# One inference step of a hybrid decoder: step seams reordered, and the key searches placed by a table

## The chip, the cores and the metric

The kernel runs on one core of one Trainium2 chip. The metric is the device time of one execution in microseconds, the median over several runs. The core has a matrix engine (TensorE, PE), a vector engine (VectorE, DVE), an activation engine (ScalarE, ACT), a general engine (GpSimd, POOL) and a queue engine (SyncE, SP) that only issues transfers here. Each engine executes its own instructions in the order in which they are written, and waits on semaphores for the others.

## What is computed

A layer with three groups of heads, for 2048 new tokens (the prompt) and for 8 single tokens with a paged past (the sample). For the prompt:

```
z = split_proj(rms_norm(x, g_pre) @ w_in)              # 1024 -> 3400 columns
scores = sum_h w_idx[h] * relu(q_idx[h] . k_idx)       # 8 indexer heads, causal
sel = top 256 keys of each query by scores             # exact, ties by position
att = softmax(q . k[sel]) v[sel]                       # 8 query heads, 2 key heads, dim 64
conv = b * conv3(c * u)                                # short convolution
mo = softmax(q_mem . mem_k) mem_v                      # 4 heads, 256 memory tokens
o = concat(att*silu(g_att), conv*silu(g_conv), mo*silu(g_mem)) @ w_out
y = x + rms_norm(o, g_post)
```

The selection is done as a mask: attention runs over all keys of the causal prefix, with a bias of -1e30 on the keys that were not selected.

## The kernel before

The prompt is cut into 16 tiles of 128 queries. Tile j sees `width(j)` = 128 (j + 1) keys. There are three stages, one after the other. Stage A projects all tiles (queries, keys, values, convolution), writes transposed copies to memory, and makes the masks of tiles 2 to 7. Stage B, which the change is about, goes over the tiles. Stage C does the sample. Stage B takes the trace from about 764 to 2319 us.

A step of stage B for tile j has these parts, in the order in which TensorE meets them:

- the gates: 8 blocks of 8 matrix products (`gate_block`, L1350) with the tile's normalised input `m.xt2`, and, interleaved with them, the indexer products of the tile two ahead (`index_pair`, L1339), whose results ScalarE rectifies (L1081) and VectorE accumulates (L1157);
- the memory scores M (L1416), which need the gates' last bank copied by ScalarE (`m.qm`, L1097, L1098), and their exponentials (L1103);
- the attention scores of head 0 (`scores_of`, L1363), the transposes (L1373) and value products (L1381) of the memory heads;
- the heads loop. For head h TensorE issues the scores of a later head (one ahead where the tile is wider than 1024 keys, otherwise two), waits for the exponential of head h, and then takes the head in chunks of 512 keys: the transposes of a chunk, then the value products of the chunk before;
- the normalised attention is transposed and gated, and the output projection (`project_out`, L1392) runs over all 16 products.

In the heads loop VectorE adds the mask to the scores and takes the maximum (`mask`, L1192, in pieces of at most 1024 keys; the last small one, L1197, releases the exponential). ScalarE takes the exponential (L1111) and copies each chunk of transposes from PSUM (`take_group`, L1055). Two PSUM slots of 1024 columns hold scores (`m.score2`), two hold transposes (`m.turn`). Who uses which slot, and what frees it, follows from the list that `plan()` writes in program order.

The 256th largest score of each query is searched bit by bit. The first 15 bits (`HIGH`) are VectorE's: each is a count over the whole width (L1171) and two tiny instructions. The last 16 (`LOW`) are ScalarE's: each is a pass over the width (L283) and two tiny instructions (L285, L286), in `refine`. `select_keys` turns the threshold into a mask. In the kernel before, the tile two ahead has its high bits in step j, the tile one ahead its low bits, and its mask is made at the end of the step.

SP loads `m.xt2` (which shares its place with half of `m.qa`), then the queries `m.qa` for the attention, after the gates have read `m.xt2`; it also stores y.

## Time and profile before

| | |
|---|---|
| median of 3 runs | 2569.94 us (2567.52 to 2579.17) |
| the profiled execution | 2576.68 us, its span 2574.9 us |
| TensorE matrix products | 2195.9 us busy, 85% of the span |
| VectorE, ScalarE | 1408.6 us (55%), 1177.4 us (46%) |
| mean granted TensorE clock | 0.868 |

The busy time of TensorE counts modelled ends of pipelined instructions. A granted clock of 1.00 is 2.4 GHz, 0.50 is 1.2 GHz. Both levels occur in stage B, and a mean between them says how long each lasted.

### The profile page before, as it was taken

The page shows a single profiled execution, that of the slowest core. Times are in us where ns is not written, and L with a number is a line of the kernel's source. Part 1 is how long each engine was busy: PE and PEld are TensorE (multiplying, and loading weights), DVE is VectorE, ACT ScalarE, POOL GpSimd, SP SyncE. Part 2 cuts the span into 40 slices and gives each one's busy share as a digit, 9 for nine tenths or more (in the row PEclk, how much of TensorE's full clock was granted, in tenths as well). Part 3 has the DMA queues.
Part 4 walks back from the last instruction along what each step waited for, and adds up shares of the span by engine and source line. Part 5 has one row for each costly group of instructions (what it writes and reads, how often), then busy time and mean ns, then how long its engine had stood idle before and what let it go on. Part 6 is the DMA issues. An engine that isn't in the chain of part 4 may idle for free.

```text
span 2574.9 us, 33463 instructions
## 1 busy us (share of the span) xinstructions
PE 2195.9 (85%) x12592; PEld 1728.9 (67%) x12592; DVE 1408.6 (55%) x3246; ACT 1177.4 (46%) x2401; POOL 134.0 (5%) x174
## 2 busy tenths in 40 slices
PE   7999899989968888898888888888878788897864
PEld 4777767667746666676676666666667668677762
DVE  2336767668421111145587777778786842434580
ACT  1112567676601122242375756667677658333000
POOL 0000000000000000000000000000000010101004
PEclk9999999999967788888898979888998889888556
DMA  7122122111123111121010110101010110114001
GB/s 267 67 82 69 65 76 69 64 65 58 57 75 115 45 46 46 61 63 56 11 58 26 35 52 11 50 11 50 11 33 11 33 44 9 44 66 140 1 1 34
DMA packets 60161, 140.05 MB, mean 54 GB/s; under 512 B 14096, under 2 KB 28344, under 8 KB 58976
## 3 DMA queue, kind: packets, MB, share of 16 engines
q1 hardware_dynamic: 57824, 127.43, 14.8%
q0 software_dynamic: 2176, 10.49, 1.2%
q8 instruction: 100, 1.64, 0.3%
q14 instruction: 61, 0.50, 0.1%
HBM read 97.92 MB, written 39.98 MB: 54 GB/s over the span
## 4 chain that ended last, share of the span: by engine, by line
PE 59%; DVE 15%; ACT 14%; issue 6%; DMA 4%; SPq 1%; POOL 1%; PEld 1%; DVEq 0%; POOLq 0%; ACTq 0%
PE psum L802 10%; PE psum L1381 8%; PE psum L1350 8%; PE psum L841 7%; PE psum L1392 7%; PE psum L1373 5%; ACT sb_lowj L283 4%; PE psum L1363 4%; PE psum L1339 2%; ACT sb_ptb L1055 2%; DVE sb_junk L1171 2%; DVE sb_sc L1157 2%; ACT sb_elow L283 2%; DMA sb_x<-in_x_prompt 1%; DMA sb_qa<-qt_s 1%
## 5 line engine op out<-in xcount | busy, mean ns | idle before, releaser
L1381 PE MATMUL psum<-sb_v,sb_ptb 128*128 128x64 f32 x2176 | 314.6, 290 | 32.3 <-ACT sb_ptb L1055 31.7
L802 PE MATMUL psum<-sb_w,sb_xt 128*128 128x512 f32 (+5 forms) x1088 | 335.7, 464 | 0.5 <-DVE sb_xt L538 0.5
L1381 PEld LDWEIGHTS psum<-sb_v,sb_ptb 128*128 128x128 f32 x2176 | 298.7, 211 | 51.3 <-ACT sb_ptb L1055 50.6
L1055 ACT ACTIVATE sb_ptb<-psum 128x512 f32<-128x512 f32 (+3 forms) x352 | 187.0, 534 | 225.4 <-PE psum L1373 224.9
L1373 PE MATMUL psum<-sb_con,sb_p 128*128 128x128 f32 x1280 | 234.7, 311 | 48.6 <-ACT sb_p L1111 27.3
L1350 PEld LDWEIGHTS psum<-sb_qa,sb_w 128*128 128x128 f32 x2048 | 247.8, 196 | 38.4 <-issue 26.0
L1350 PE MATMUL psum<-sb_qa,sb_w 128*128 128x128 f32 x2048 | 251.4, 280 | 25.7 <-DMA sb_w<-in_w_in 24.5
L1392 PE MATMUL psum<-sb_wo,sb_mix 128*128 128x512 f32 x512 | 256.2, 664 | 13.4 <-DVEq L1307 13.4
L802 PEld LDWEIGHTS psum<-sb_w,sb_xt 128*128 128x128 f32 (+1 forms) x1088 | 181.5, 187 | 126.7 <-issue 114.2
L841 PE MATMUL psum<-sb_xt,sb_w 128*128 128x128 f32 x2048 | 237.3, 275 | 0.0
L1363 PE MATMUL psum<-sb_ks,sb_qa 128*128 128x512 f32 (+3 forms) x640 | 190.3, 434 | 54.8 <-DMA sb_qa<-qt_s 31.2
L841 PEld LDWEIGHTS psum<-sb_xt,sb_w 128*128 128x128 f32 x2048 | 234.3, 192 | 1.1
L1171 DVE TENSOR_SCALAR_CACHE_REDUCE sb_junk<-sb_sc,sb_l_c 128x1152 bf16<-128x1152 f32 (+7 forms) x120 | 225.1, 1876 | 1.3
L1373 PEld LDWEIGHTS psum<-sb_con,sb_p 128*128 128x128 f32 x1280 | 173.8, 168 | 71.8 <-ACT sb_p L1111 45.8
L283 ACT ACTIVATE sb_lowj<-sb_sc,sb_l_ncand,sb_l_scl 128x1152 bf16<-128x1152 f32 (+7 forms) x128 | 219.4, 1714 | 1.1
L1392 PEld LDWEIGHTS psum<-sb_wo,sb_mix 128*128 128x128 f32 x512 | 108.4, 215 | 153.8 <-issue 134.6
L1192 DVE CUSTOM_DVE_ANT_0 sb_p<-psum,sb_bias 128x1024 f32<-128x1024 f32 (+7 forms) x128 | 126.5, 989 | 143.1 <-PE psum L1363 98.4
L1363 PEld LDWEIGHTS psum<-sb_ks,sb_qa 128*128 128x128 f32 x640 | 130.4, 224 | 91.9 <-DMA sb_qa<-qt_s 34.4
L1081 ACT ACTIVATE sb_r<-psum 128x512 f32<-128x512 f32 (+3 forms) x224 | 116.8, 551 | 117.3 <-PE psum L1339 71.2
L1339 PE MATMUL psum<-sb_ks,sb_qi 128*128 128x512 f32 (+3 forms) x448 | 130.2, 418 | 42.7 <-ACT sb_r L1081 40.1
L1157 DVE SCALAR_TENSOR_TENSOR sb_sc<-sb_r,sb_widx,sb_sc 128x512 f32<-128x512 f32 (+3 forms) x196 | 136.0, 694 | 54.1 <-ACT sb_r L1081 40.7
L1111 ACT ACTIVATE sb_p<-sb_p,sb_nmax 128x128 f32<-128x128 f32 (+15 forms) x128 | 153.2, 1197 | 12.9 <-DVE sb_nmax L1197 12.8
(395 smaller groups left out, 2658.3 us busy)
## 6 DMA issues: line engine op xcount, KB each, us to landing
qt_s<-sb_qt SPq DMA_DIRECT2D x32, 512.0 KB, 3.0
sb_x<-in_x_prompt SPq DMA_DIRECT2D x16, 512.0 KB, 4.8
xt_s<-sb_xt SPq DMA_DIRECT2D x16, 512.0 KB, 2.6
sb_qa<-xt_s SPq DMA_DIRECT2D x16, 512.0 KB, 3.2
sb_qa<-qt_s SPq DMA_DIRECT2D x16, 512.0 KB, 3.5
sb_qa<-qt_s SPq DMA_DIRECT2D x32, 256.0 KB, 4.8
sb_xres<-in_x_prompt SPq DMA_DIRECT2D x16, 512.0 KB, 4.8
out_y_prompt<-sb_y SPq DMA_DIRECT2D x16, 512.0 KB, 3.0
```

The source lines that it names most:

```text
L283: return act.activation(junk, sc, ACT.Sign, bias=f.ncand[:, p], scale=f.scl[:, p], accum_out=f.tally[:])
L802: mm = pe.matmul(out, m.xt[:, p, k, 0:n], m.w1[:, k, lo:hi], start=(k == 0), stop=(k == KD - 1))
L841: mm = pe.matmul(m.pc[bank][:, j * P:(j + 1) * P], m.w1[:, k, lo:lo + P], m.xt[:, p, k, :], start=(k == 0), stop=(k == KD - 1))
L1055: act.activation(m.ptb[:, g, 0:cols], m.turn[slot][:, 0:cols], ACT.Copy).then_inc(s.t_act, 1)
L1157: ins = dve.scalar_tensor_tensor(out=out, in0=r, scalar=wi, in1=out, op0=ALU.mult, op1=ALU.add)
L1171: return dve.tensor_scalar(m.junk[:, 0:w], m.sc[i % 3][:, 0:w], f.c[:, i % 2:i % 2 + 1], 0.0, ALU.is_ge, ALU.add, accum_out=f.cnt[:])
L1339: mm = pe.matmul(m.score(slot)[:, e, 0:c[1]], m.qi[:, x, 2 * hp + e, :], m.ks[:, 0, c[0]:c[0] + c[1]], start=(x == 0), stop=(x == 1))
L1350: mm = pe.matmul(m.turn[slot][:, (b % 4) * P:(b % 4 + 1) * P], m.w2[:, k, b * P:(b + 1) * P], m.xt2[:, k, :], start=(k == 0), stop=(k == K ...
L1363: mm = pe.matmul(m.score2(slot)[:, lo:lo + n], m.qa[:, x, h, :], m.ks[:, kv, c[0] + lo:c[0] + lo + n], start=(x == 0), stop=(x == 1))
L1373: mm = pe.transpose(m.turn[slot][:, x * P:(x + 1) * P], src[:, lo + x * P:lo + (x + 1) * P], ident)
L1381: mm = pe.matmul(o, m.ptb[:, g, x * P:(x + 1) * P], v, start=st, stop=sp)
L1392: mm = pe.matmul(m.ybank[:, 512 * x:512 * x + 512], m.mix[:, k, :], m.wo[:, k, 512 * x:512 * x + 512], start=(k == first), stop=(k == last))
```

## The change

The tables, cut to two lines each. A key is the step; the first text is for the heads loop, the second for the tail behind it. `B9 4` is four high bits of tile 9, `X9` hands the search to ScalarE, `S8` makes the mask of tile 8. `LOW_AT` has the low bits.

```diff
+XT_APART = 8
+INDEX_AT = {-1: 8, 0: 9, 2: 10, 4: 11, 6: 12, 7: 13, 9: 14, 10: 15}
+SEARCH_AT = {
...
+    8: ("B12 9", "X12, S11"), 9: ("B13 8", "B13 4"), 10: ("B13 3, X13, S12", "B14 4"),
+LOW_AT = {
...
+    7: ("11 3", "11 6"), 8: ("11 7", "12 2"), 9: ("12 9", "12 5"), 10: ("13 3", "13 5"), 11: ("13 8", "14 3"),
```

On TensorE, the tail of step j holds the gates and memory scores of tile j + 1, then the output projection of tile j, with the indexer products of some tile (by `INDEX_AT`, in units of 1024 keys) between them, and the first scores of tile j + 1.

```diff
+    def tail(j):
+        products(j, -1)
+        if j + 1 < NT:
+            pe.wait_ge(s.xt2_ld, 16 * (j + 2))
+        for b in range(8):
+            if j + 1 < NT:
+                gate_block(j + 1, b)
+            products(j, b)
+        if j + 1 < NT:
+            memory(j + 1)
+        if j >= 0:
+            pe.wait_ge(s.att, j + 1)
+            turn_group(("ta", j), m.att, 0, 4)
...
+            project_out(j, 1, 8)
+            project_out(j, 0, 12)
+        if j + 1 < NT:
+            pe.wait_ge(s.qa_ld, 48 * (j + 2))
+            scores_of(j + 1, 0)
```

On ScalarE, the projection's result is now copied to SBUF before it is squared, and in the heads loop the exponential of the next head stands behind the first chunk's copy; the low bits stand behind the last chunk's.

```diff
         for h in range(NH):
-            w = width(j)
-            act.wait_ge(s.nb, NH * j + h + 1)
-            act.activation(m.p[:, h % 2, 0:w], m.p[:, h % 2, 0:w], ACT.Exp, bias=m.nmax[:, h:h + 1], scale=SCALE,
-                           accum_out=m.l[:, h:h + 1]).then_inc(s.exp, 1)
-            q = refine(u, q)
-            for n, c in enumerate(chunks(w, 512)):
+            for n, c in enumerate(chunks(width(j), 512)):
                 take_group(("t", j, h, c))
-                if n < 2:
-                    q = refine(u, q)
...
+                if n == 0 and h + 1 < NH:
+                    exponential(j, h + 1)
+            for t in low_portion(j, 0, h):
+                refine(t)
+        tail(j)
```

On VectorE, the pieces of `mask` for the next head are called by `ahead()`, around the instructions of a bit; before, the count stood first and the pieces of the same head followed.

```diff
+            if kind == "B":
...
+                ahead()
...
+                ch.inc(dve.tensor_scalar(junk, sc, f.c[:, p], 0.0, ALU.is_ge, ALU.add, accum_out=f.cnt[:]))
+                ahead()
+                ch.wait()
+                ch.inc(dve.tensor_scalar(f.g[:], f.cnt[:], f.k[:, p], powers[:, it:it + 1], ALU.is_lt, ALU.mult))
+                ahead()
```

For the transfers, `m.xt2` has a place of its own for tiles up to 8 (the upper half of `m.p[:, 0]`), so that `m.qa` can be loaded as soon as the last scores are out; from tile 9 on it still shares `m.qa`. The masks of tiles 8 to 14 go through memory (`m.stage`, `io.bias_s`), like those of tiles 2 to 7.

```diff
+    def load_xt2(j):
+        if j > XT_APART:
+            sp.wait_ge(s.s_last, j)
+        elif j >= 1:
+            sp.wait_ge(s.z2_done, 2 * j)
```

What stands in a row at the places that the prediction speaks of, first before and then with the change. On TensorE, the seam between tiles 1 and 2 (`sb_wo,sb_mix` is the output projection, `sb_w` the gates, `sb_mkt,sb_qm` the memory scores, `sb_ks,sb_qa` attention scores, `sb_con` transposes). Before:

```order
L1381 MATMUL psum<-sb_v,sb_ptb 128x64 x4
L1373 MATMUL psum<-sb_con,sb_p 128x128 x4
L1392 MATMUL psum<-sb_wo,sb_mix 128x512 x16
L1350 MATMUL psum<-sb_qa,sb_w 128x128 x64
L1416 MATMUL psum<-sb_mkt,sb_qm 128x256 x4
L1363 MATMUL psum<-sb_ks,sb_qa 128x384 x4
L1373 MATMUL psum<-sb_con,sb_p 128x128 x8
L1381 MATMUL psum<-sb_mkv,sb_ptb 128x64 x8
```

And with the change:

```order
L1567 MATMUL psum<-sb_v,sb_ptb 128x64 x4
L1536 MATMUL psum<-sb_p,sb_w 128x128 x64
L1582 MATMUL psum<-sb_mkt,sb_qm 128x256 x4
L1559 MATMUL psum<-sb_con,sb_p 128x128 x4
L1591 MATMUL psum<-sb_wo,sb_mix 128x512 x16
L1549 MATMUL psum<-sb_ks,sb_qa 128x384 x2
L1559 MATMUL psum<-sb_con,sb_p 128x128 x8
L1549 MATMUL psum<-sb_ks,sb_qa 128x384 x2
L1567 MATMUL psum<-sb_mkv,sb_ptb 128x64 x8
```

The gates and memory scores have moved from behind the projection to between the last value products and the transposes of the attention.

On ScalarE, one head of tile 9, which has 1280 keys in chunks of 512, 512 and 256 (`sb_p,sb_l<-sb_p,sb_nmax` is the exponential, `sb_ptb<-psum` the copy of a chunk, `sb_lowj` a low bit's pass). Before:

```order
L1111 ACTIVATE sb_p,sb_l<-sb_p,sb_nmax 128x1280
L283 ACTIVATE sb_lowj,sb_l_tally<-sb_sc,sb_l_ncand,sb_l_scl 128x1408
L1055 ACTIVATE sb_ptb<-psum 128x512
L285 ACTIVATE sb_l_way<-sb_l_tally,sb_l_thr 128x1
L1055 ACTIVATE sb_ptb<-psum 128x512
L286 ACTIVATE sb_l_ncand<-sb_l_way,sb_l_ncand,sb_l_step 128x1
L1055 ACTIVATE sb_ptb<-psum 128x256
```

And with the change:

```order
L1178 ACTIVATE sb_ptb<-psum 128x512
L1197 ACTIVATE sb_p,sb_l<-sb_p,sb_nmax 128x1280
L1178 ACTIVATE sb_ptb<-psum 128x512
L1178 ACTIVATE sb_ptb<-psum 128x256
L297 ACTIVATE sb_l_way<-sb_l_tally,sb_l_thr 128x1
L298 ACTIVATE sb_l_ncand<-sb_l_way,sb_l_ncand,sb_l_step 128x1
L295 ACTIVATE sb_lowj,sb_l_tally<-sb_sc,sb_l_ncand,sb_l_scl 128x1664
```

The exponential, which is now that of the next head, stands between the copies of the first and the second chunk of this head.

On VectorE, one head of the same tile (`sb_p,sb_mx<-psum,sb_bias` is a piece of the mask, `sb_nmax` the last instruction before the exponential, the wide `sb_l_cnt<-sb_sc` a count of a high bit). Before:

```order
L1171 TENSOR_SCALAR sb_junk,sb_l_cnt<-sb_sc,sb_l_c 128x1536
L1192 ISA sb_p,sb_mx<-psum,sb_bias 128x1024
L1192 ISA sb_mx 128x1
L1211 TENSOR_SCALAR sb_l_g<-sb_l_cnt,sb_l_k,sb_con 128x1
L1192 ISA sb_p,sb_mx<-psum,sb_bias,sb_mx 128x256
L1192 ISA sb_mx 128x1
L1217 SCALAR_TENSOR_TENSOR sb_l_c<-sb_l_c,sb_con,sb_l_g 128x1
L1197 TENSOR_SCALAR sb_nmax<-sb_mx 128x1
```

And with the change:

```order
L1346 ISA sb_p,sb_mx<-psum,sb_bias 128x1024
L1346 ISA sb_mx 128x1
L1381 TENSOR_SCALAR sb_r,sb_l_cnt<-sb_sc,sb_l_c 128x1792
L1346 ISA sb_p,sb_mx<-psum,sb_bias,sb_mx 128x256
L1346 ISA sb_mx 128x1
L1384 TENSOR_SCALAR sb_l_g<-sb_l_cnt,sb_l_k,sb_con 128x1
L1351 TENSOR_SCALAR sb_nmax<-sb_mx 128x1
L1387 SCALAR_TENSOR_TENSOR sb_l_c<-sb_l_c,sb_con,sb_l_g 128x1
```

The count has moved from ahead of the first mask piece to between the first piece and the second.

## Rows read from the trace of the kernel before

**Rows 1.** The page: its span, and each engine's busy time.

```profile
span 2574.9 us, 33463 instructions
...
PE 2195.9 (85%) x12592; PEld 1728.9 (67%) x12592; DVE 1408.6 (55%) x3246; ACT 1177.4 (46%) x2401; POOL 134.0 (5%) x174
```

**Rows 2.** Heads loops of tiles 0 to 7 as windows: busy us by engine.

```profile
sum 191.10, PE 167.94 PEld 147.42 DVE 87.78 ACT 105.29 POOL 0.00; mean PE 20.99 PEld 18.43 DVE 10.97 ACT 13.16 POOL 0.00
```

**Rows 3.** Heads loops of tiles 8 to 15 (here 9, 12): us; busy PE, PEld, DVE, ACT, POOL; clock; DMA.

```profile
1536.70:1581.00 44.30, 39.17 (x284) 35.27 (x284) 32.89 (x77) 35.83 (x69) 0.00 (x0) 0.95 0.04 13
...
1902.10:1961.10 59.00, 50.91 (x370) 46.58 (x370) 40.73 (x79) 47.88 (x82) 0.00 (x0) 0.94 0.03 10
...
sum 436.00, PE 389.60 PEld 352.43 DVE 259.30 ACT 335.98 POOL 4.00; mean PE 48.70 PEld 44.05 DVE 32.41 ACT 42.00 POOL 0.50
```

**Rows 4.** Everything between heads loops, 17 windows: first, last, sum.

```profile
763.80:803.00 39.20, 28.91 (x164) 25.68 (x164) 4.00 (x12) 4.76 (x15) 0.00 (x0) 0.67 0.70 257
...
2300.30:2318.70 18.40, 16.49 (x36) 7.28 (x36) 9.24 (x23) 0.01 (x1) 0.00 (x0) 0.84 0.00 1
sum 927.80, PE 768.98 PEld 557.36 DVE 512.53 ACT 355.48 POOL 70.76; mean PE 45.23 PEld 32.79 DVE 30.15 ACT 20.91 POOL 4.16
```

**Rows 5.** Timeline, TensorE, tile 9's heads: start us, us, instruction, [idle before].

```profile
1559.72 1.41 PE L1363 MATMUL psum<-sb_ks,sb_qa 128*128 128x512 f32 x6
...
1562.91 1.10 PE L1381 MATMUL psum<-sb_v,sb_ptb 128*128 128x64 f32 x8 [0.51 <-ACT sb_ptb L1055]
1563.86 0.39 PE L1373 MATMUL psum<-sb_con,sb_p 128*128 128x128 f32 x2
```

**Rows 6.** Timeline, VectorE, the same heads: mask pieces, last small one, a count.

```profile
1554.02 0.15 DVE L1197 TENSOR_SCALAR sb_nmax<-sb_mx 128x1 f32<-128x1 f32 x1
...
1557.91 1.81 DVE L1171 TENSOR_SCALAR_CACHE_REDUCE sb_junk<-sb_sc,sb_l_c 128x1536 bf16<-128x1536 f32 x1
...
1560.93 1.22 DVE L1192 CUSTOM_DVE_ANT_0 sb_p<-psum,sb_bias 128x1024 f32<-128x1024 f32 x1 [1.20 <-PE psum L1363]
...
1562.85 0.14 DVE L1197 TENSOR_SCALAR sb_nmax<-sb_mx 128x1 f32<-128x1 f32 x1
```

**Rows 7.** Timeline, ScalarE, the same heads: an exponential and a chunk's copy.

```profile
1554.20 1.36 ACT L1111 ACTIVATE sb_p<-sb_p,sb_nmax 128x1280 f32<-128x1280 f32 x1 [0.96 <-DVE sb_nmax L1197]
...
1562.28 0.58 ACT L1055 ACTIVATE sb_ptb<-psum 128x512 f32<-128x512 f32 x1
```

**Rows 8.** Timeline, tile 9's first heads, at the lower clock: scores and mask.

```profile
1536.84 2.47 PE L1363 MATMUL psum<-sb_ks,sb_qa 128*128 128x512 f32 x6
1538.92 1.23 DVE L1192 CUSTOM_DVE_ANT_0 sb_p<-psum,sb_bias 128x1024 f32<-128x1024 f32 x1 [3.84 <-PE psum L1363]
```

**Rows 9.** Timeline, tile 7's last heads, at the lower clock: value products.

```profile
1353.61 1.81 PE L1381 MATMUL psum<-sb_v,sb_ptb 128*128 128x64 f32 x8
1355.21 1.06 PE L1373 MATMUL psum<-sb_con,sb_p 128*128 128x128 f32 x4
```

**Rows 10.** Windows around two stretches of little work, columns as in rows 3.

```profile
796.00:812.00 16.00, 13.81 (x59) 12.32 (x60) 4.46 (x27) 5.88 (x24) 0.00 (x0) 0.50 0.10 33
...
1304.00:1308.00 4.00, 1.78 (x8) 1.13 (x8) 3.06 (x8) 3.60 (x9) 0.00 (x0) 1.00 0.66 194
1308.00:1312.00 4.00, 1.96 (x8) 1.26 (x8) 2.85 (x4) 1.73 (x5) 0.83 (x1) 0.68 0.00 0
```

**Rows 11.** Timeline, TensorE, seam of tile 2: gates, memory scores, first scores.

```profile
894.79 14.84 PE L1350 MATMUL psum<-sb_qa,sb_w 128*128 128x128 f32 x128
910.56 1.13 PE L1416 MATMUL psum<-sb_mkt,sb_qm 64*128 64x256 f32 x8 [0.93 <-ACT sb_gate L1098]
915.61 1.65 PE L1363 MATMUL psum<-sb_ks,sb_qa 128*128 128x384 f32 x4 [3.92 <-DMA sb_qa<-qt_s]
```

**Rows 12.** Timeline, TensorE: the output projection of tile 9.

```profile
1583.57 14.00 PE L1392 MATMUL psum<-sb_wo,sb_mix 128*128 128x512 f32 x32 [0.84 <-DVEq L1307]
```

**Rows 13.** Timeline, TensorE: two indexer heads on 512 keys, among the gates.

```profile
1501.44 1.17 PE L1339 MATMUL psum<-sb_ks,sb_qi 128*128 128x512 f32 x4
```

**Rows 14.** Timeline, ScalarE: the square over 1024 columns.

```profile
1482.29 1.02 ACT L1121 ACTIVATE sb_gate<-psum 128x1024 bf16<-128x1024 f32 x1 [7.78 <-PE psum L1392]
```

More of the change, by code:

```diff
@@ L1136, in b_vector @@
     causal = m.part("causal")
-    bits = m.part("bit").bitcast(I32)
+    bits, powers = m.part("bit").bitcast(I32), m.part("pow")
     f = m.late
@@ new lines, in gate_att, with tail @@
+    def gate_att(j):
+        slot, num, _, count = turns.of[("ta", j)]
+        dve.wait_ge(s.t_done, num)
+        dve.wait_ge(s.t_dve, count - 1)
+        if j >= 1:
+            dve.wait_ge(s.y_half, 2 * j)
+        dve.tensor_tensor(m.mix[:, 0:4, :].rearrange("p b n -> p (b n)"), m.turn[slot][:], m.gate[:, j % 2, 0:512],
+                          ALU.mult).then_inc(s.t_dve, 1)
+        dve.wait_ge(s.t_dve, count)
+        dve.sem_inc(s.gated, 1)
+    def tail(j):
+        todo = search_steps(j, 1)
+        if j >= 0:
+            take_att(j)
+        for x in range(8):
+            behind(j, portion(todo, 8, x), True)
+            accumulate(j, x)
+            if j + 1 < NT:
+                if x == 1:
+                    gates(j + 1, 0)
+                if x == 3:
+                    gates(j + 1, 1)
+            if x == 3 and j >= 0:
+                gate_att(j)
+            if x == 3 and j + 1 < NT:
+                memory(j + 1)
@@ L1277, in b_vector @@
+    tail(-1)
+    dve.wait_ge(s.gp_ld, 16)
+    ch.link(dve.tensor_scalar(m.gpost[:], m.gpost[:], 0.5, None, ALU.mult))
+    for j in range(NT):
+        for x in range(3):
+            mask(j, 0, x)
+        todo = search_steps(j, 0)
+        for h in range(NH):
+            behind(j, portion(todo, NH, h), False, h + 1 if h + 1 < NH else None)
             if h == 1:
@@ L1284, in b_vector @@
                                   m.ml[:].unsqueeze(2).to_broadcast([P, NMH, HD]), ALU.mult).then_inc(s.mo, 1)
-            for _ in range(1, its):
-                search(i, done)
-                done += 1
-            if h == 2:
+            if h == (6 if j < 6 else 2) and j >= 1:
+                normalise(j - 1)
+            if h == 4:
                 slot, num, _, _ = turns.of[("to", j)]
```

586 lines of the change are left out of this document (333 added, 253 removed), and 5 rows, old and new, of tables (LOW_AT, SEARCH_AT).

## The prediction

> **What bounds the kernel now.** The page comes first. TensorE is busy 85% of a span of 2574.9 us and the vector engine 55% [rows 1]. So the kernel looks bound by TensorE, but an average over three stages hides where it waits. The windows come next, cut at the heads loops of the 16 tiles. Stage B is 191.1 us of heads for tiles 0 to 7 [rows 2], 436.0 us of heads for tiles 8 to 15 [rows 3], and 927.8 us of everything between [rows 4], 1554.9 us together. The change touches these and nothing else. Last, the timelines of one head and one seam show which wait ends last.
>
> In the seams TensorE does dense work, 14.84 us of gates and 14.00 us of output projection, and between them it waits: 0.93 us for the copy ahead of the memory scores, 3.92 us for the queries, which are loaded only when the gates have read `m.xt2` [rows 11, 12]. In the wide heads it is close to its own pace: tile 9 takes 44.3 us for 8 heads, 5.5 us each, with TensorE busy for 39.2 us and ScalarE for 35.8 us [rows 3].
>
> **The change, part by part.**
>
> *Seams.* Behind the value products there are now, without indexer work, the gates 14.9, the wait and memory scores 0.9 + 1.1, four transposes 0.5 (I take it from their share of the rows' pace) and the projection 14.0: 31.4 us [rows 11, 12]. The wait for the queries goes, since they are loaded at the last scores, or from tile 9 on at the gates' end, with 16 us of projection as cover; uncovered they would cost the 3.9 us again. The attention's normalisation is covered by the gates.
>
> The start of a step gets longer. ScalarE now does the exponential of head 0 and a square before the copies of the memory heads, and TensorE waits for those copies. At 1280 keys that is 1.21 from first scores to mask (1559.72 to 1560.93), 1.92 to the last small instruction (1562.85), 0.18 to the exponential (1554.02 to 1554.20), 1.35 for it, 1.1 for the square, 0.63 from a copy's start to the product that waits for it (1562.28 to 1562.91), and 1.9 for the memory's value products at 0.95 for eight: 8.3 us [rows 5, 6, 7, 14]. I take 6.1 for tiles 0 to 3, 7.1 for 4 to 7 and 8.7 beyond. Without tile 0, whose start is in the opening window, that is 116 us, and 126 with some of it at the lower clock.
>
> The indexer products of tiles 9 to 15 are 91 units of 128 by 1024 in work, eight heads each over widths that sum to 91 times 128 keys. A block on 1024 columns takes 1.17 us with its overlap, about 1.05 alone [rows 13], so 8 x 91/8 x 1.05 = 96 us, and 1 us more in each of seven seams, where a rectification stands ahead of the copy: 102 us. ScalarE's and VectorE's part, some 1.0 and 1.3 us a block (a mask piece of 1024 is 1.22 [rows 6], twice a smaller operation would be 1.5), fits beside 2.9 us of TensorE's. The products of tile 8 fall into the wait for the weights at the start, and I leave the opening at 39.2 us [rows 4]. Where work behind the heads starts at 1.2 GHz, it loses about 2.5 us, as a projection does now.
>
> Sum between heads: 39.2 + 15 tails x (31.4 + 2.5) + 102 + 126 + 18.4 for the last projection [rows 4] + 9 for masks made in a tail that run over = 803 us, against 927.8. That is **125 us gained**; from 105 to 160 if the small terms are off.
>
> *Narrow heads, tiles 0 to 7.* Two heads of scores are ahead there, the order of exponential and copies binds nothing new. Tiles 3, 5 and 7 get a mask made on VectorE within the heads, and tiles 6 and 7 lose counts. I take 185 for 191.1 [rows 2], 6 us gained, within 10 either way.
>
> *Wide heads, tiles 8 to 15.* Here the scores are one head ahead, and a head has three or four chunks. TensorE issues the scores of head h + 1 first, then the transposes and products of head h; the products of its second chunk wait for that chunk's copy. ScalarE makes this copy after the exponential of head h + 1, which needs the mask of the scores just issued. And the scores of head h + 2 stand behind these products. So each head goes once round a ring: scores to mask 1.21, mask to last small 1.92, to the exponential 0.18, exponential 1.35, copy 0.63, eight products 0.95 [rows 5, 6, 7]. That is 6.24 us at 1280 keys. Before, the copies of head h stood ahead of that exponential, and the ring was open.
>
> Where a high bit goes with the head, its count now stands between the two mask pieces: 1.81 us at 1536 keys [rows 6], in proportion 2.1 at 1792, and the ring is 8.35 us. What is queued behind the waiting exponential on ScalarE are the second and third copies and the low bits; TensorE waits for the copies. Seven of eight heads go round; the last, and the first bit's preparation, add 4 to 6 us. Tiles 8 to 15 then take 60, 67, 57, 67, 77, 66, 67 and 69 us: rings of 8.0, 8.35, 6.45 (three with a count), 9.0, 10.3 (at four chunks a second group of products comes in, 0.95), 8.4, 8.7 and 9.0. Sum 530 against 436.0: **94 us lost** with the clock at 2.4 GHz.
>
> *The clock.* In such a ring TensorE has about 4.5 us of work in 8.3. In the trace a stretch of 4 us with TensorE busy for 1.78 was at 2.4 GHz, and in the next 4 us the clock fell to 1.2 (mean 0.68). The heads of tile 0 ran at 1.2 GHz throughout, although TensorE was busy for 13.8 of 16 us [rows 10]. At 1.2 GHz scores to mask take 2.08 us for 1.21, and eight products 1.60 for 0.95 [rows 8, 9], so the ring grows by 1.5 us, by 2.2 at four chunks. If the lower level is held for four fifths of the time in tiles 8, 9, 11 and 12, two fifths in 10 and a quarter in the last three (there TensorE itself becomes the bound for part of it), that is 30 + 12 + 18 = **60 us more**; 0 if the clock stays up, 90 if it stays down.
>
> The Trainium skill speaks for the opposite. "Perfetto Trace Analysis", section Optimization Strategy, says that a kernel whose most contended engine changes over time may gain by interleaving its regimes, which is what the tables do; by that alone the sum would be 131 us gained. "TensorE: Matmul & The Clock Gate", section Loop structure matters more than you think, says that VectorE's work between matmuls does not cost the warm clock as long as the next matmuls follow at once; in a closed ring they don't, as far as rows 10 bear it out.
>
> *Sum.* -125 - 6 + 94 + 60 = +23 us on 2576.7, the profiled execution's own time, which is 6.7 above the median of the runs shown. On the median: 2570 + 23 = **2593 us**.
>
> **The rivals.**
>
> *The clock holds.* Then the ring costs 94, not 154: 2570 - 131 + 94 = 2533, faster. Against it are rows 10; for it, that tiles 10 and 13 to 15 keep TensorE busy for 0.7 of the ring. It decides at about 37 us of clock loss.
>
> *The ring is hidden.* If exponential and copies overlap as before, wide heads stay at 436 or gain from having fewer counts: 2570 - 131 = 2439. The order of the rows on ScalarE speaks against it, and I see no second path to the second chunk.
>
> *A balance.* Seams at 150 gained, heads at 150 lost: 2564. Nothing in the rows excludes it, each side is a sum of terms with 20% on it.
>
> *Much slower.* The clock stays at 1.2 GHz through wide heads and the first third of each tail, 90 + 5 x 3 us more than none, and masks made in the heads (tiles 10, 13) hold back the next mask by 3 us each: 2570 - 125 + 94 + 105 + 15 = 2659.
>
> **How the numbers follow.** A measurement of this kernel tells about 0.5%, 13 us, from nothing. The forecast, a loss of 13 to 60 us, has 0.38; much slower 0.12; the balance, within 13 us, 0.20; the clock that holds, with seams somewhat better, 0.19; the hidden ring 0.11. So slower 0.50, same 0.20, faster 0.30. The range leaves out the hidden ring and some of each end: 2505 to 2660. The forecast's own range is 2583 to 2630.
>
> **What would show it.** Right: between the value products and the gates no wait; the wait for `m.qa` gone; stage B without heads near 800 us; in tile 9 the second chunk's products waiting 3 us and more for the copy, the exponential idle for the small VectorE instruction, and heads of 8 to 10 us; mean clock in wide heads below 0.8. Wrong: wide heads at their old length or below 480 us in sum, or seams below 770 us. The first would break the ring, the second would say that I priced the tails too high.

## The result, and the profile after

The changed kernel takes 2638.63 us (median of 4 runs, 2632.69 to 2649.75) against 2574.56 for the kernel before (4 runs, 2567.52 to 2587.29; the median of the first three, from which the forecast set out, is 2569.94): ratio 1.0248, 95% interval 1.0193 to 1.0304. It is slower by 2.5%; that it is slower is clear of the noise, that it is slower by more than 2% is not quite. The forecast was 2593 us, a loss of 23, inside a range of 2505 to 2660. The measured loss is 64 us, so the time lies in the range, but above the 2583 to 2630 that the forecast had as its own.

The page of the changed kernel, its busy times and the groups of the steps that the prediction argued about:

```profile
span 2630.9 us, 33369 instructions
...
PE 2220.6 (84%) x12592; PEld 1788.6 (68%) x12592; DVE 1404.2 (53%) x3150; ACT 1195.4 (45%) x2337; POOL 114.7 (4%) x174
...
L1567 PE MATMUL psum<-sb_v,sb_ptb 128*128 128x64 f32 x2176 | 351.2, 313 | 119.9 <-ACT sb_ptb L1178 118.5
...
L1197 ACT ACTIVATE sb_p<-sb_p,sb_nmax 128x128 f32<-128x128 f32 (+15 forms) x128 | 153.4, 1198 | 130.9 <-DVE sb_nmax L1351 130.4
```

The shares say nothing: TensorE 84% busy for 85% [rows 1]. The group lines say where to look: the value products wait 118.5 us for copies, the exponentials 130.4 us for VectorE's last small instruction. The windows, cut as in [rows 2 to 4] (narrow heads; tiles 9 and 12 and the sum of the wide heads; first, last and sum between heads), say how much:

```profile
sum 204.90, PE 171.03 PEld 152.76 DVE 139.88 ACT 132.78 POOL 14.83; mean PE 21.38 PEld 19.09 DVE 17.48 ACT 16.60 POOL 1.85
...
1510.40:1589.50 79.10, 59.09 (x286) 54.30 (x286) 37.56 (x81) 43.04 (x73) 2.35 (x1) 0.65 0.07 25
...
1900.40:1999.80 99.40, 72.15 (x372) 64.65 (x372) 45.74 (x85) 50.38 (x79) 2.35 (x1) 0.71 0.06 21
...
sum 620.90, PE 486.78 PEld 440.43 DVE 273.69 ACT 320.44 POOL 22.85; mean PE 60.85 PEld 55.05 DVE 34.21 ACT 40.05 POOL 2.86
...
763.80:802.40 38.60, 33.77 (x212) 29.62 (x210) 16.40 (x27) 14.89 (x31) 0.00 (x0) 0.85 0.87 307
...
2355.90:2371.10 15.20, 14.39 (x36) 6.39 (x36) 9.26 (x23) 0.60 (x1) 0.00 (x0) 1.00 0.01 3
sum 781.50, PE 691.79 PEld 522.77 DVE 441.50 ACT 360.84 POOL 17.92; mean PE 40.69 PEld 30.75 DVE 25.97 ACT 21.23 POOL 1.05
```

Between heads 146 us were gained, in the narrow heads 14 lost, in the wide heads 185 lost. The sum is +52 us, and the profiled spans differ by 56 (what lies outside stage B has 3.6 of it). The wide heads' loss is two things. TensorE's idle time there went from 436.0 - 389.6 = 46 us to 620.9 - 486.8 = 134, and its busy time from 389.6 to 486.8 us for the same products. The second is the clock: in tile 9 the granted clock is 0.65, before 0.95, in tile 12 0.71 for 0.94. Between heads it went the other way: of the 146 us gained there, 77 are busy time (769.0 to 691.8 us for the same products) and 69 idle time.

One turn of the ring in tile 9, timelines of TensorE, VectorE and ScalarE:

```profile
1534.25 2.48 PE L1549 MATMUL psum<-sb_ks,sb_qa 128*128 128x512 f32 x6
...
1540.12 0.39 PE L1559 MATMUL psum<-sb_con,sb_p 128*128 128x128 f32 x2
1542.26 1.30 PE L1567 MATMUL psum<-sb_v,sb_ptb 128*128 128x64 f32 x8 [1.74 <-ACT sb_ptb L1178]
1543.31 2.48 PE L1549 MATMUL psum<-sb_ks,sb_qa 128*128 128x512 f32 x6
...
1536.35 1.22 DVE L1346 CUSTOM_DVE_ANT_0 sb_p<-psum,sb_bias 128x1024 f32<-128x1024 f32 x1 [4.87 <-PE psum L1549]
...
1537.49 2.08 DVE L1381 TENSOR_SCALAR_CACHE_REDUCE sb_r<-sb_sc,sb_l_c 128x1792 bf16<-128x1792 f32 x1
...
1539.49 0.48 DVE L1346 CUSTOM_DVE_ANT_0 sb_p<-psum,sb_bias,sb_mx 128x256 f32<-128x256 f32 x1
...
1540.09 0.14 DVE L1351 TENSOR_SCALAR sb_nmax<-sb_mx 128x1 f32<-128x1 f32 x1
...
1540.26 1.36 ACT L1197 ACTIVATE sb_p<-sb_p,sb_nmax 128x1280 f32<-128x1280 f32 x1 [2.04 <-DVE sb_nmax L1351]
...
1541.62 0.85 ACT L1178 ACTIVATE sb_ptb<-psum 128x512 f32<-128x512 f32 x2
```

Read it as a circle. Scores start at 1534.25 and reach the mask at 1536.35 (2.10 us, for 1.21 in [rows 5, 6]), the count stands inside the mask (2.08), the last small instruction comes at 1540.09, the exponential runs from 1540.26, the second copy from 1541.62, the products that waited for it from 1542.26, and the next scores at 1543.31. That is 9.06 us a head, where the kernel before needed 5.5.

The groups on TensorE from the first wide head to the last, seams included, first before, then after, show which waits are new:

```profile
L1381 PE MATMUL psum<-sb_v,sb_ptb 128*128 128x64 f32 x1600 | 222.8, 285 | 28.4 <-ACT sb_ptb L1055 28.3
L1363 PE MATMUL psum<-sb_ks,sb_qa 128*128 128x512 f32 (+3 forms) x442 | 122.5, 419 | 24.1 <-DMA sb_qa<-qt_s 11.9 <-ACT sb_p L1103 11.1
```

```profile
L1567 PE MATMUL psum<-sb_v,sb_ptb 128*128 128x64 f32 x1600 | 258.6, 314 | 107.0 <-ACT sb_ptb L1178 106.0
L1559 PE MATMUL psum<-sb_con,sb_p 128*128 128x128 f32 x884 | 165.9, 318 | 24.7 <-DVE sb_mix L1489 22.2 <-PE psum L1549 2.4
L1549 PE MATMUL psum<-sb_ks,sb_qa 128*128 128x512 f32 (+3 forms) x442 | 158.9, 519 | 3.1 <-PE psum L1567 2.4 <-PE psum L1522 0.6
```

The wait of the scores for queries and memory exponentials, in the seams between these tiles, is gone (24.1 to 3.1), the wait for copies is 78 us longer, and there is a wait that the prediction did not have, 22.2 us for `sb_mix`. It is the bank with the memory output's transposes. The change transposes the memory output at the end of head 3, and VectorE gates it in its fifth turn (h = 4), behind that turn's count and masks, which are those of head 5. Head 4's second chunk needs the bank.

### The profile page after: what moved, and what is told of

Read it like the earlier page. It is cut to its first block and busy times, and to the rows that moved or that the text cites. A ratio compares the mean times of both kernels' runs of the same rounds, so it can differ in the third digit from the quotient of the medians.

```text
span 2630.9 us, 33369 instructions
## 1 busy us (share of the span) xinstructions
PE 2220.6 (84%) x12592; PEld 1788.6 (68%) x12592; DVE 1404.2 (53%) x3150; ACT 1195.4 (45%) x2337; POOL 114.7 (4%) x174
## 5 line engine op out<-in xcount | busy, mean ns | idle before, releaser
L1567 PE MATMUL psum<-sb_v,sb_ptb 128*128 128x64 f32 x2176 | 351.2, 313 | 119.9 <-ACT sb_ptb L1178 118.5
L1567 PEld LDWEIGHTS psum<-sb_v,sb_ptb 128*128 128x128 f32 x2176 | 334.3, 232 | 143.4 <-ACT sb_ptb L1178 142.8
L1591 PE MATMUL psum<-sb_wo,sb_mix 128*128 128x512 f32 x512 | 231.5, 595 | 0.0
L1549 PE MATMUL psum<-sb_ks,sb_qa 128*128 128x512 f32 (+3 forms) x640 | 222.9, 495 | 6.9 <-PE psum L1567 4.5
L1197 ACT ACTIVATE sb_p<-sb_p,sb_nmax 128x128 f32<-128x128 f32 (+15 forms) x128 | 153.4, 1198 | 130.9 <-DVE sb_nmax L1351 130.4
L1549 PEld LDWEIGHTS psum<-sb_ks,sb_qa 128*128 128x128 f32 x640 | 155.3, 262 | 43.0 <-issue 15.4
L1381 DVE TENSOR_SCALAR_CACHE_REDUCE sb_r<-sb_sc,sb_l_c 128x2048 bf16<-128x2048 f32 (+7 forms) x83 | 159.9, 1926 | 0.8
L1536 PE MATMUL psum<-sb_p,sb_w 128*128 128x128 f32 x1152 | 150.5, 291 | 0.4
L1536 PEld LDWEIGHTS psum<-sb_p,sb_w 128*128 128x128 f32 x1152 | 147.9, 206 | 4.2 <-issue 0.9
L1522 PEld LDWEIGHTS psum<-sb_ks,sb_qi 128*128 128x128 f32 x448 | 82.3, 198 | 75.1 <-issue 45.1
L1536 PE MATMUL psum<-sb_qa,sb_w 128*128 128x128 f32 x896 | 110.0, 284 | 0.7
```

The costliest lines, as they stand in the source:

```text
L1381: ch.inc(dve.tensor_scalar(junk, sc, f.c[:, p], 0.0, ALU.is_ge, ALU.add, accum_out=f.cnt[:]))
L1522: mm = pe.matmul(m.score2(at)[:, lo:lo + n], m.qi[:, x, h, :], m.ks[:, 0, c[0] + lo:c[0] + lo + n], start=(x == 0), stop=(x == 1))
L1536: mm = pe.matmul(m.turn[slot][:, (b % 4) * P:(b % 4 + 1) * P], m.w2[:, k, b * P:(b + 1) * P], m.xt2(j)[:, k, :], start=(k == 0), stop=(k = ...
L1549: mm = pe.matmul(m.score2(slot)[:, lo:lo + n], m.qa[:, x, h, :], m.ks[:, kv, c[0] + lo:c[0] + lo + n], start=(x == 0), stop=(x == 1))
L1567: mm = pe.matmul(o, m.ptb[:, g, x * P:(x + 1) * P], v, start=st, stop=sp)
L1591: mm = pe.matmul(m.ybank[:, 512 * x:512 * x + 512], m.mix[:, k, :], m.wo[:, k, 512 * x:512 * x + 512], start=(n == 0), stop=(n == KD - 1))
```

## The experiments

The lengths in the table are read from each kernel's windows, cut like the ones above. Narrow is the sum over the heads of tiles 0 to 7, wide over those of tiles 8 to 15, and between is the rest of stage B. The windows are those of one profiled execution, so they do not add up to the median to the microsecond. Each ratio is to the kernel before as run beside that kernel.

```
kernel        median us  ratio to before, 95%     narrow  wide (busy)    between
before        2574.56    1                        191.1   436.0 (389.6)  927.8
changed       2638.63    1.0248 (1.0193, 1.0304)  204.9   620.9 (486.8)  781.5
exp_last      2566.01    0.9951 (0.9934, 0.9968)  208.1   540.2 (457.0)  790.3
masks_first   2567.65    0.9958 (0.9939, 0.9977)  211.0   544.5 (445.8)  777.3
both          2551.99    0.9913 (0.9886, 0.9940)  206.5   531.3 (448.4)  784.7
fill          2646.05    1.0277 (1.0248, 1.0307)  205.5   640.8 (575.9)  770.2
mix_first     2640.74    1.0251 (1.0211, 1.0292)  212.5   611.7 (483.9)  785.8
three         2511.61    0.9738 (0.9714, 0.9762)  209.0   492.2 (427.0)  791.7
four          2482.99    0.9638 (0.9608, 0.9668)  207.1   458.0 (411.6)  780.1
before_ring   2700.44    1.0467 (1.0401, 1.0533)  191.1   535.2 (439.2)  938.3
start         2382.61    0.9240 (0.9225, 0.9256)  193.1   451.9 (400.0)  710.2
narrow        2487.26    0.9663 (0.9639, 0.9686)  191.2   455.4 (410.1)  791.2
fill_one      2621.39    1.0175 (1.0158, 1.0192)  206.3   612.6 (505.4)  774.1
all           2377.13    0.9233 (0.9213, 0.9254)  181.9   452.4 (401.2)  716.1
```

**exp_last: the ring opened on ScalarE.**

```diff
...
             for n, c in enumerate(parts):
                 take_group(("t", j, h, c))
-                if n == 0 and h + 1 < NH:
+                if n == (len(parts) - 1 if len(parts) > 2 else 0) and h + 1 < NH:
                     exponential(j, h + 1)
```

> The changed kernel, but in tiles 8 to 15 ScalarE makes the exponential of head h + 1 behind the last chunk's copy of head h and not behind the first. Nothing else moves. Ring theory: the ring opens, the wide heads go from 620.8 us to between 440 and 500, the granted clock there rises from 0.65-0.88 to 0.9 and more, and the time goes from 2639 to some 2460 to 2520 us. Rival, the load: if it is the counts between the mask pieces, or VectorE's and ScalarE's work in those heads, that sets their length, they stay above 580 us and the time above 2595. The seams stay at 781 us under both.

Wide heads 540.2 us, time 2566. Both lie between what the ring theory and its rival had said: 81 us of the 185 went, and the granted clock in the wide heads is still 0.70 to 0.88. The group lines show the copies' wait down from 106.0 to 35.8, the other wait standing, and 12.8 us of waits for exponentials, which now come later:

```profile
L1568 PE MATMUL psum<-sb_v,sb_ptb 128*128 128x64 f32 x1600 | 254.8, 312 | 36.2 <-ACT sb_ptb L1178 35.8
L1560 PE MATMUL psum<-sb_con,sb_p 128*128 128x128 f32 x884 | 163.9, 314 | 40.7 <-DVE sb_mix L1490 25.7 <-ACT sb_p L1197 12.8 <-PE psum L1550 2.1
```

The ring was real, but my theory that it was everything fell here.

**masks_first: the count out of the ring on VectorE.**

```diff
         for kind, t, x in todo:
...
+            while before:
+                ahead()
             if kind == "B":
```

> The changed kernel with one edit on VectorE alone: in the heads loop both mask pieces and the small operation behind them come ahead of the high bit's count, not around it. Ring theory: some 35 heads of tiles 8 to 13 have a count of about 2.1 us inside the ring, so 35 x 2.1 = 74 us go and the wide heads come to about 545 us, the time to about 2565. Tiles 14 and 15, which have no counts, stay at 73 and 77 us. Rival, the clock sets the length of the ring: with less work in it the clock falls further and half or more of the 74 us is not seen (2600 us and more).

Wide heads 544.5 us, time 2567.65: both numbers as expected, 76 us less for some 35 counts. Tile 14 takes 72.3 us and tile 15, expected at 77, takes 80.7. The sum is not idle time alone: 35 of the 76 us are idle time (134.1 to 98.7) and 41 are busy time (486.8 to 445.8); in tile 9 the granted clock rose from 0.65 to 0.82. So the length came out as the counts' own time in the ring, but the clock had a part in it that the expectation did not have.

**both.** The two edits together.

> Both edits: the exponential behind the last copy in tiles 8 to 15, and the mask pieces ahead of the count everywhere. Ring theory: the open ring has slack for a count, so this is within 20 us of the kernel with the first edit alone, 2450 to 2510 us, and beats the kernel before. If the count between the pieces were a cost of its own, independent of the ring, it would be 60 us and more below that kernel.

Wide heads 531.3. The time is 14 us below exp_last, within the 20 that had been expected: the two edits take the same ring apart, so they do not add up (81 and 76 us alone, 90 together, in the wide heads). The time, 2552, is above the range of 2450 to 2510, for what exp_last had missed too.

**fill: three more products a head, to raise the clock.**

```diff
             for c in chunks(width(j), 512):
+                if c[0] == 1024:
+                    slot = slot_of(turns, ("t", j, h, c))
+                    for x in range(3):
+                        pe.matmul(m.turn[slot][:], m.wo[:, 0, 0:P], m.wo[:, 0, 0:512], start=True, stop=True)
                 turn_group(("t", j, h, c), m.p[:, h % 2, :], c[0], c[1] // P)
```

> The changed kernel, ring closed as it is, with three more products of 512 columns (f32, of a constant matrix with itself, results overwritten) on TensorE ahead of the third chunk's transposes in every wide head, in the time in which TensorE waits for the second copy (about 2 us a head in tile 9). It tests the clock's part. Clock theory: TensorE idles less, the granted clock in the wide heads rises above 0.85, scores and products shrink by up to 1.5 us a head, and the wide heads lose 30 to 60 us of their 620.8 although work was added (time 2580 to 2610). If the clock has no part, or isn't moved by such work, the wide heads stay or grow by up to 64 x 0.9 = 58 us (2639 to 2700).

The time did not fall: 2646, wide heads 640.8 us, which are the numbers of the side that gave the clock no part. The filler, 193 us, is more than the 134 us of idle time can hold. But the groups on TensorE answer the question:

```profile
L1567 PE MATMUL psum<-sb_v,sb_ptb 128*128 128x64 f32 x1600 | 219.7, 282 | 33.5 <-ACT sb_ptb L1178 32.7
L1651 PE MATMUL psum<-sb_wo 128*128 128x512 f32 x384 | 193.0, 642 | 0.0
```

The filler (L1651) is 193.0 us of 575.9. The kernel's own products take 383 us, near the 389.6 of the kernel before, where the changed kernel needs 486.8. The value products say the same without a subtraction: 222.8 us before, 258.6 changed, 219.7 here. The granted clock is 0.86 to 0.98. So 193 us of added work cost 20 us in the wide heads, and the 97 us of additional busy time were the clock.

**fill_one.** One such product a head.

> The changed kernel, ring closed, with one product of 512 columns as filler in a wide head and not three. Three were 193 us of work in the wide heads, which got only 20 us longer, while the granted clock rose from 0.65-0.88 to 0.86-0.98 and the other products took 88 us less. Clock theory: one is 64 us of work, it lies in the 133 us in which TensorE idles there, and the clock rises by a part of that: time 2600 to 2630 us, below the changed kernel without it. If the clock wants more than that, or the ring's own stations (mask, exponential, copy) are all that counts: 2635 to 2650.

2621.39 us, 17 below the changed kernel and within the clock theory's range. The intervals of the two ratios, 1.0158 to 1.0192 here and 1.0193 to 1.0304, just miss each other. With 79.3 us of work added the wide heads are 8 us shorter and the stretches between heads 7; the own products take 505.4 - 79.3 = 426 us instead of 487. Work that is thrown away makes this kernel faster, by 0.7%.

**mix_first: the memory output gated at the head of its turn.**

```diff
         for h in range(NH):
-            behind(j, portion(todo, NH, h), False, h + 1 if h + 1 < NH else None)
             ...
             if h == 4:
                 slot, num, _, _ = turns.of[("to", j)]
                 ...
+            behind(j, portion(todo, NH, h), False, h + 1 if h + 1 < NH else None)
```

> The changed kernel with one edit: on VectorE, in the heads loop's fifth turn, the gating of the memory output (which frees the bank that holds its transposes) stands ahead of that turn's count and mask pieces, not behind them. The profile of the changed kernel has 8 waits on it in the wide heads, 22 us in sum, which the prediction did not have. Theory of two waits (the ring and this bank): these 22 us go, and some clock with them, wide heads from 621 to 585-600 us, time 2600 to 2617. Rival, the ring alone: TensorE only waits for the copy instead, the wide heads stay within 8 us of 621 and the time within 10 of 2639.

The rival has it: 2640.74, no change that can be measured, and 9 us in the wide heads, 1 more than it allowed. The wait for `sb_mix` is gone, and the wait for copies has grown by 16.5 us:

```profile
L1567 PE MATMUL psum<-sb_v,sb_ptb 128*128 128x64 f32 x1600 | 259.5, 315 | 123.0 <-ACT sb_ptb L1178 122.5
L1559 PE MATMUL psum<-sb_con,sb_p 128*128 128x128 f32 x884 | 163.1, 314 | 2.4 <-PE psum L1549 2.4
```

**three: the same edit on an open ring.**

> The exponential behind the last copy in tiles 8 to 15, mask pieces ahead of the count, and the gating of the memory output ahead of both. Theory of two waits: without the ring nothing else takes the wait's place, so its 29 us go whole, and with TensorE no longer idle for 3 to 4 us at a place the granted clock in the wide heads rises from 0.71-0.88 to above 0.88, worth 15 to 40 us more: 2552 - 45 to 2552 - 70 = 2480 to 2507 us. Rival, a clock that is low for another reason: 2520 to 2530.

2511.61 us, 40 below the kernel with two edits; 4.6 us above the range's end. Wide heads 492.2 for 531.3. Of the 39 us, 18 are idle time and 21 busy time (448.4 to 427.0). The same edit is worth nothing that can be measured with the ring closed and 40 us with it open. But its 29 us did not go whole: the copies' wait, 39.6 us with two edits, is 50.0 now, and the clock stays between 0.75 and 0.95:

```profile
L1570 PE MATMUL psum<-sb_v,sb_ptb 128*128 128x64 f32 x1600 | 252.5, 310 | 40.1 <-ACT sb_ptb L1178 39.6
L1562 PE MATMUL psum<-sb_con,sb_p 128*128 128x128 f32 x884 | 160.4, 309 | 40.4 <-DVE sb_mix L1492 29.2 <-ACT sb_p L1197 8.8 <-PE psum L1552 2.4
```

```profile
L1570 PE MATMUL psum<-sb_v,sb_ptb 128*128 128x64 f32 x1600 | 241.9, 301 | 50.4 <-ACT sb_ptb L1178 50.0
L1562 PE MATMUL psum<-sb_con,sb_p 128*128 128x128 f32 x884 | 152.9, 299 | 12.4 <-ACT sb_p L1197 9.9 <-PE psum L1552 2.4 <-DVE sb_mix L1481 0.2
```

**four: low bits one by one.** At the end of a head the changed kernel has all its low-bit instructions in a row, ahead of the next head's first copy.

```diff
...
                 take_group(("t", j, h, c))
+                if n < 2 and low and done[low[0]] % 3:
+                    refine(low.pop(0))
                 if n == (len(parts) - 1 if len(parts) > 2 else 0) and h + 1 < NH:
                     exponential(j, h + 1)
-            for t in low_portion(j, 0, h):
-                refine(t)
+                    low += low_portion(j, 0, h)
+                    if low and done[low[0]] % 3 == 0:
+                        refine(low.pop(0))
+            while len(low) > (0 if h == NH - 1 else 2):
+                refine(low.pop(0))
```

> As the kernel with three edits, and the low bits' instructions on ScalarE go one by one into the heads, as before the change: the long pass behind the exponential, the short ones behind the first and the second copy, at most two left over to the next head. In the changed kernel all three or four of a head stand together ahead of the next head's first copy. Theory: waits for copies fall from 40 us to about 28 in the wide heads (as before the change) and by 5 to 10 in the narrow ones, with some clock: 15 to 35 us below the kernel with three edits. Rival: the same work on ScalarE costs the same wherever it stands, within 8 us of that kernel.

2482.99 us, 28.6 less, wide heads 458.0. The copies' wait in the wide heads fell from 50.0 to 32.0 us, near the 28.3 of before:

```profile
L1578 PE MATMUL psum<-sb_v,sb_ptb 128*128 128x64 f32 x1600 | 227.5, 289 | 32.2 <-ACT sb_ptb L1178 32.0
```

The narrow heads stayed at 207.1 (209.0), against my 5 to 10 us.

**before_ring: the ring alone, in the kernel before.**

```diff
...
-            act.wait_ge(s.nb, NH * j + h + 1)
-            act.activation(m.p[:, h % 2, 0:w], m.p[:, h % 2, 0:w], ACT.Exp, bias=m.nmax[:, h:h + 1], scale=SCALE,
-                           accum_out=m.l[:, h:h + 1]).then_inc(s.exp, 1)
-            q = refine(u, q)
+            if h == 0 or w <= 1024:
+                exponential(j, h)
+            if w <= 1024:
+                q = refine(u, q)
             for n, c in enumerate(chunks(w, 512)):
                 take_group(("t", j, h, c))
+                if n == 0 and h + 1 < NH and w > 1024:
+                    exponential(j, h + 1)
-                if n < 2:
+                if n < 2 and w <= 1024:
                     q = refine(u, q)
+            for _ in range(3 if w > 1024 else 0):
+                q = refine(u, q)
```

> One part of the change alone, on the kernel before: in tiles 8 to 15 ScalarE makes the exponential of head h + 1 behind the first copy of head h, and the three low-bit instructions of a head stand behind its last copy. Seams, tables and VectorE's order are those of before. Ring theory: the ring closes without a count in it, 6.1 to 9.0 us a head by the prediction's rows, some 457 us for the wide heads at full clock against 436, and up to 60 more by the clock: time 2595 to 2655 us, and TensorE waits for the second copy for 60 us and more (28 before). Rival, what counts is where search work stands and not the exponential's place: within 10 us of 2577.

2700.44 us, 124 more than before: the sign is the theory's, the size above its range of 2595 to 2655. The profiled spans differ by 117 us. The wide heads went from 436.0 to 535.2, of which TensorE's idle time is 50 and its busy time 50 us; 10 are in the seams and 7 outside stage B. The copies' wait went from 28.3 to 91.7 us, where the theory had 60 and more:

```profile
L1391 PE MATMUL psum<-sb_v,sb_ptb 128*128 128x64 f32 x1600 | 237.9, 296 | 92.4 <-ACT sb_ptb L1055 91.7
```

Not a seam, a table or a count was touched, so the exponential's place, with the low bits behind the copies, is enough for such a loss. How it divides between these two was not tried.

**start: copies ahead of the exponential and the square.**

```diff
     for j in range(NT):
         for x in range(2):
             take_group(("tm", j, x))
+        exponential(j, 0)
+        if j >= 1:
+            square(j - 1)
```

(and the exponential and the square leave the tail, except for the last tile's square).

> As the kernel with four edits, and at the start of a step ScalarE makes the two copies of the memory heads first, then the exponential of head 0, then the square of the last output (in the changed kernel: exponential, square, copies). In the changed kernel TensorE waits 56.6 us in sum for these copies, 15 times. Theory: the copies fit under head 0's mask, so these waits go, and TensorE waits instead for head 0's exponential, for about 1 to 2 us a step: 20 to 45 us below the kernel with four edits, time 2438 to 2463. Rival, scores to mask to exponential of head 0 is as long a chain anyway: within 10 us of 2483.

2382.61 us: 100 less than the kernel with four edits, more than twice what I had expected. Its profiled span is 88 us shorter; by the windows 70 of them lie between heads, 14 in the narrow heads and 6 in the wide ones. The products that waited, over the whole execution, in the kernel with four edits and in this one:

```profile
L1578 PE MATMUL psum<-sb_mkv,sb_ptb 128*128 128x64 f32 x256 | 50.9, 382 | 56.7 <-ACT sb_ptb L1178 56.7
```

```profile
L1582 PE MATMUL psum<-sb_mkv,sb_ptb 128*128 128x64 f32 x256 | 32.9, 284 | 3.1 <-ACT sb_ptb L1178 3.1
```

And the start of tile 8, TensorE's timeline, in the changed kernel and in this one:

```profile
1391.06 1.06 PE L1559 MATMUL psum<-sb_con,sb_p 128*128 128x128 f32 x8
1396.34 3.65 PE L1567 MATMUL psum<-sb_mkv,sb_ptb 128*128 128x64 f32 x16 [4.22 <-ACT sb_ptb L1178]
1400.29 2.36 PE L1549 MATMUL psum<-sb_ks,sb_qa 128*128 128x512 f32 x6 [0.30 <-PE psum L1567]
```

```profile
1360.26 1.97 PE L1582 MATMUL psum<-sb_mkv,sb_ptb 128*128 128x64 f32 x16 [0.39 <-ACT sb_ptb L1178]
1362.54 1.35 PE L1564 MATMUL psum<-sb_ks,sb_qa 128*128 128x512 f32 x6 [0.30 <-PE psum L1582]
```

A wait of 4.22 us was followed by products at half speed, 3.65 us for 1.97 and 2.36 for 1.35; the granted clock over them is 0.50 in the changed kernel and 1.00 in this one. The 54 us of waits went, and the products of the same group became 18 us shorter. The waits for exponentials grew only from 19.8 to 25.0 us, against the 1 to 2 us a step that had been expected.

**narrow: search work out of the heads of tiles 0, 1, 2 and 4.**

```diff
-    0: ("B8 3", "B8 8"), 1: ("B8 4", "X8, B9 4"), 2: ("B9 2", "B9 5"), ...
+    0: ("", "B8 11"), 1: ("", "B8 4, X8, B9 4"), 2: ("", "B9 7"), ...
-    4: ("B10 4", "B10 5"), ...
+    4: ("", "B10 9"), ...
```

(and the low bits of tiles 8 and 9 likewise, `2: ("", "8 13")` and `4: ("", "9 13")`). The edit stands on the kernel with four edits.

> As the kernel with four edits, and the counts of tiles 8 to 10 and the low bits of tiles 8 and 9 that the tables put into the heads of tiles 0, 1, 2 and 4 are put into the tails of the same steps (other numbers in the two tables, nothing else). Theory: search work in heads that last 2 to 4 us is what made the narrow heads 16 us longer than before, where tiles 0 to 5 had none: heads of tiles 0 to 7 from 207 to about 192, tails by 0 to 8 longer, time 2468 to 2480. Rival, the narrow heads are longer by the order of exponential and copies or by the clock that they start with: they stay above 202.

The narrow heads fell from 207.1 to 191.2 us, the sum of before the change, and the stretches between heads grew by 11. The time, 2487, is that of the kernel with four edits and not the 2468 to 2480 of the theory: the search work costs about the same in either place. The sum hides the tiles (heads of each, us):

```
tile      0     1     2     3     4     5     6     7    sum
before  11.6  15.9  15.0  17.9  26.4  28.2  37.9  38.2  191.1
four    15.0  15.4  20.4  24.0  35.3  29.0  30.6  37.4  207.1
narrow  11.1  13.3  19.4  22.9  26.4  29.1  32.5  36.5  191.2
all     11.1  13.2  14.9  23.6  23.5  31.4  29.8  34.4  181.9
```

Tiles 0, 1 and 4 come back with their search work gone. Tile 4's 9 us are in part clock, 0.60 with four edits and 0.84 here; in the changed kernel the same work gave it 29.3 us at 0.79. Tile 2 stays 4 us above before, at a clock of 0.66 where it was 1.00, and tile 3, whose mask was not moved, 5 us; tile 6 is 5 us below.

**all.** Start and narrow together.

> The kernel with four edits plus both of the others, the new start of a step and the search work of tiles 0, 1, 2 and 4 in the tails. The two act in different places, so what they give adds up: 2425 to 2455 us by the theories, 2475 and more by both rivals.

2377.13 us, 0.923 of the kernel before (0.9213 to 0.9254). It is below the range of 2425 to 2455, since start gave more than expected, but only 5 us under start alone, and the two intervals overlap: of narrow's part nothing can be measured in the time. In the heads both parts show: tile 2 is at 14.9 us and a clock of 1.00 again, as before the change.

## Why the prediction was right in its sign and its range

*Seams.* Forecast 125 us gained, measured 146. The range was 105 to 160. No wait for queries, and no wait between value products and gates, as predicted. The stretch from the gates to the next scores I had priced too high: 31.4 us and 2.5 for a start at the lower clock. Behind tile 8's heads it is 30.5 us, with the gates at full speed:

```profile
1469.58 14.89 PE L1536 MATMUL psum<-sb_qa,sb_w 128*128 128x128 f32 x128
...
1500.03 1.74 PE L1549 MATMUL psum<-sb_ks,sb_qa 128*128 128x512 f32 x6
```

Behind the heads of tiles 1 and 3 it is 32.4 and 32.7 us. The granted clock between heads is mostly 0.92 to 0.97, before mostly 0.82 to 0.86, and the last projection took 15.2 us for 18.4. The sum had put the clock into the seams as a cost only, where shorter busy time for the same products is half of the gain. A step's start I had priced too low: 8.7 us from tile 8 on, measured 10.1 (tile 8) to 14.4 (tile 12) from the first scores to the end of the memory's value products. It was the seam's real weakness: with start the stretches between heads are 70 us shorter.

*Narrow heads.* Forecast 6 us gained, measured 14 lost, outside the 10 either way. I had counted masks in three tiles, and counts that tiles 6 and 7 lose, and nothing for the search work that tiles 0 to 5 get. With that of tiles 0, 1, 2 and 4 moved out again, narrow gives 191.2 us. That this is the length before is partly a balance: tiles 2 and 3 are still 4 and 5 us longer and tile 6 is 5 shorter. The tables were the larger part, and the clock behind the slow starts another, as tile 2 shows (19.4 us in narrow, 14.9 in all).

*Wide heads, the ring.* The mechanism was right: exp_last and masks_first each take some 80 us away, and before_ring makes the loss in a kernel without the other edits. Heads of 9.06 us and a mean clock below 0.8 (0.77 over the wide heads) came as forecast. The wait of 3 us and more for the second copy did not, save in tile 9's first head (6.29 us); in the heads behind it the wait is 2.69 us at most, and 1.74 us in the turn shown above, where TensorE itself works longer at the lower clock. Ring and clock together were priced at 94 + 60 = 154 us, and 185 were measured. In idle time the wide heads lost 134 - 46 = 88. But this sum hides a term that I had missed, the bank of the memory output: 22 us of it are that wait, 16.5 of which the ring would have had anyway. Opened step by step, in this order, the 185 us divide as follows: ring and count 90, the bank 39, the row of low bits 34, and 22 that are left (458.0 against 436.0). These 22 are busy time alone (411.6 against 389.6 us); the idle time, 46.4 us, is that of before. Low bits in a row ahead of the first copy were the second thing not priced; I had only put them behind the exponential in the queue.

*The clock.* The term was 60 us, with 0 and 90 as bounds; TensorE's busy time grew by 97. The share of time was not what failed. I took the lower level for four fifths of the time in tiles 8, 9, 11 and 12, two fifths in 10 and a quarter in the last three. The granted clocks, from 0.65 to 0.88, give 0.64, 0.70, 0.46 and 0.58, then 0.40, then 0.32, 0.24 and 0.28, so less than I took in the first four and about as much in the others. What was too small is the cost in a head: I counted only the two stations on the ring, the scores up to the mask and eight products, 1.5 us (2.2 at four chunks), but in tile 9 all of a head's products together take 19.9 / 8 = 2.5 us longer (59.1 against 39.2 us for the tile). How much of this growth fills a wait and how much lengthens a head no run separates, so 97 against 60 is a comparison of sizes and not of the same quantity. The rival that the clock holds fell; fill shows what the products would take at the higher clock, 383 us, but not what the ring alone would cost.

*The sum.* -125 - 6 + 94 + 60 = +23 was forecast, -146 + 14 + 88 + 97 = +53 measured, in stage B. The seams gained 21 us more than forecast, the wide heads lost 31 more and the narrow heads 20 more, so the errors partly cancelled. That the time stayed inside a range 155 us wide is in part this luck; the direction and the ring are not. By its number the time is nearer to the rival "much slower" (2659) than to the forecast (2593). Its reasons did not come: the clock does not stay at the lower level through the wide heads (0.65 to 0.88), and in the tails it is higher than before.

The Trainium skill's page "TensorE: Matmul & The Clock Gate", section Loop structure matters more than you think, says that VectorE's work between matmuls does not cost the warm clock if the next matmuls follow at once. The pair in start agrees as far as it goes, though it was ScalarE's copy that TensorE waited for: with 0.39 us before the products they run at full speed, behind 4.22 us at half. The Trainium skill's page "Perfetto Trace Analysis", section Optimization Strategy, says that interleaving the regimes of a kernel may gain. The seams (146 us) and, with the order repaired, the kernel as a whole (0.923) are in line with that; the changed kernel as a whole (1.025) is not, and no run here separates the interleaving from the other parts of the change.

What stays open is how the loss of before_ring divides between the exponential's place and the low bits, and why TensorE's busy time in the wide heads is still 22 us above that of before when the idle time is not.

## What to carry to other kernels

When work is moved into a loop, write down for each engine's queue what stands behind the moved instruction and follow it round until it comes back to its own start. A closed ring of 9 us a head is invisible in the shares (84% for 85%) and plain in one turn of the timeline. Take waits away in the order in which they hide each other: an edit that measured nothing in the closed ring was worth 40 us in the open one. A sum that comes back to its old value is not yet an explanation; look at its parts (the narrow heads). And where the engine that bounds the kernel idles for some microseconds at one place, count what the clock takes from the instructions behind it as well: here the wide heads lost 97 us in busy time and 88 us in idle time.
